# Part of the input projection moved from the indexer stage into the latents stage, between its transposes

### What is the reference?

```python
# one layer, SEQ = 2048 tokens, D_MODEL = 2048, D_IN = 3920, float32
h = rmsnorm(x, mix_norm_g[l]) * (1 + sc1) + sh1
z = h @ w_in[l]
cq, ckv, k_idx, w_idx, mq, mk, mv, mo, mi, mf = jnp.split(z, split_pts, axis=-1)   # 512, 256, 64, 8, 512, 512, 1024, 1024, 4, 4
att = dsa_attention(rmsnorm(cq, cq_norm_g[l]), rmsnorm(ckv, ckv_norm_g[l]), k_idx, w_idx,
                    w_uq[l], w_uk[l], w_uv[l], w_qidx[l])
hm = mlstm(mq.reshape(B, S, NH, MLSTM_QK_DIM), mk.reshape(B, S, NH, MLSTM_QK_DIM),
           mv.reshape(B, S, NH, MLSTM_V_DIM), mi + mlstm_i_b[l], mf + mlstm_f_b[l])
...
# the indexer, inside dsa_attention, per block of 128 queries
q_idx = (cq @ w_qidx).reshape(B, S, N_IDX_HEADS, IDX_DIM)          # 8 heads of 64
isc = jax.nn.relu(jnp.einsum('bqhd,bsd->bqhs', qi, k_idx).astype(jnp.float32))
isc = jnp.einsum('bqh,bqhs->bqs', wb.astype(jnp.float32), isc)
isc = jnp.where(causal[None], isc, -jnp.inf)
_, idx = lax.top_k(isc, k_sel)                                      # k_sel = 256
```

### What does the change do?

The ring of w_in weights moves to the scope around both stages. The latents stage loads the first column block's weights and h tiles, and multiplies the first 8 of the 112 tiles of z (row tiles 0 to 7 of column block 0): half a tile of z behind the transposes of each of its 16 row tiles. ACT copies each out of PSUM, and the sync engine stores it. The loops of the stage are unrolled, and the norm of row tile t+1 (ACT) and its scaling (DVE) are issued ahead of the copies of row tile t. The indexer keeps the weights in slot 0, starts at tile 8 and shares out the other 104.

```diff
--- before.py
+++ after.py
@@ -761,11 +761,14 @@
         with ExitStack() as ictx:
             kiT=ictx.enter_context(nc.sbuf_tensor("kiT", [128, S], F32))
             wi=ictx.enter_context(nc.sbuf_tensor("w_idx", [128, TT, NIH], F32))
-            latents(nc, zt, z, cq_g, ckv_g, cqT, ckvT, kiT, wi, ident, x1, x1n)
-            indexer(nc, w_qidx, cqT, kiT, wi, bias, h_tiles, w_in, zt)
+            wz=ictx.enter_context(nc.sbuf_tensor("w_in_ring", [128, 2, KD, ZN2], F32))
+            latents(nc, zt, z, cq_g, ckv_g, cqT, ckvT, kiT, wi, ident, x1, x1n, h_tiles, w_in, wz)
+            indexer(nc, w_qidx, cqT, kiT, wi, bias, h_tiles, w_in, zt, wz)
         attention(nc, w_uq, w_uk, w_uv, cqT, ckvT, bias, ident, yt, s_col, ada_w, ada_b, mod)
 
-def latents(nc, zt, z, cq_g, ckv_g, cqT, ckvT, kiT, wi, ident, x1, x1n):
+Z0=TT//2
+
+def latents(nc, zt, z, cq_g, ckv_g, cqT, ckvT, kiT, wi, ident, x1, x1n, h_tiles, w_in, wz):
 
     NL=QR+KR
     NT=Q_TILES+KV_TILES+1
@@ -783,6 +786,13 @@
         cleared=sem("spare_rows_cleared")
         grow=sb("gain_rows", [Q_TILES+KV_TILES, 128])
         gcol=sb("gain_cols", [128, Q_TILES+KV_TILES])
+        hT=sb("hT_tiles", [128, 2, KD, 128])
+        stage=sb("z_stage", [128, 2, ZN2])
+        hT_loaded=[sem(f"hT_loaded{j}") for j in range(2)]
+        w_in_loaded=[sem(f"w_in_loaded{j}") for j in range(2)]
+        z_acc=sem("z_acc")
+        z_copied=sem("z_copied")
+        z_stored=[sem(f"z_stored{j}") for j in range(2)]
         ps=ctx.enter_context(nc.psum_tensor("lat_ps", [128, 8, 512], F32))
         loaded=[sem(f"loaded{j}") for j in range(2)]
         const_loaded=sem("const_loaded")
@@ -815,80 +825,113 @@
             sp.dma_start(grow[Q_TILES:], ckv_g.rearrange("l (k p) -> (l k) p", p=128)).then_inc(const_loaded, 16)
             with nc.allow_non_contiguous_dma(reason="short rows"):
                 sp.dma_start(wi[:], z.rearrange("(t p) n -> p t n", p=128)[:, :, Z_WI:Z_WI+NIH]).then_inc(const_loaded, 16)
-            with sp.Fori(0, TT//2) as g:
-                for j in range(2):
-                    sp.wait_ge(turned, g*2+j+1)
-                    sp.dma_start(zl[:, j, 0:NL+ID], zt[g*2+j, :, 0:NL+ID]).then_inc(loaded[j], 16)
-                    sp.dma_start(zl[:, j, NL+ID:], zt[g*2+j, :, Z_KI:Z_KI+ID]).then_inc(loaded[j], 16)
+            wv=w_in.rearrange("l (k p) n -> p (l k) n", p=128)
+            def load(t):
+                j=t%2
+                sp.dma_start(zl[:, j, 0:NL+ID], zt[t, :, 0:NL+ID]).then_inc(loaded[j], 16)
+                sp.dma_start(zl[:, j, NL+ID:], zt[t, :, Z_KI:Z_KI+ID]).then_inc(loaded[j], 16)
+            for t in range(2): load(t)
+            sp.dma_start(hT[:, 0], h_tiles[0]).then_inc(hT_loaded[0], 16)
+            for i in range(2): sp.dma_start(wz[:, 0, i*8:i*8+8],
+                    wv[:, i*8:i*8+8, ZA:ZA+ZN2]).then_inc(w_in_loaded[i], 16)
+            sp.dma_start(hT[:, 1], h_tiles[1]).then_inc(hT_loaded[1], 16)
+            for t in range(TT):
+                if t+2<TT:
+                    sp.wait_ge(turned, t+1)
+                    load(t+2)
+                if t%2:
+                    u=t//2
+                    sp.wait_ge(z_acc, u+1)
+                    if u+2<Z0: sp.dma_start(hT[:, u%2], h_tiles[u+2]).then_inc(hT_loaded[u%2], 16)
+                    sp.wait_ge(z_copied, u+1)
+                    sp.dma_start(zt[u, :, ZA:ZA+ZN2], stage[:, u%2]).then_inc(z_stored[u%2], 16)
+            for j in range(2): sp.wait_ge(z_stored[j], 16*Z0//2)
         @block.tensor
         def _(pe):
-            pe.sem_inc(turned, 2)
             pe.wait_ge(made, 3)
             pe.wait_ge(const_loaded, 48)
             nc.tensor.transpose(ps[:, 0, 0:Q_TILES+KV_TILES], grow[:],
                     ident[0:Q_TILES+KV_TILES, 0:Q_TILES+KV_TILES]).then_inc(gturned, 1)
             pe.wait_ge(gready, 1)
-            with pe.Fori(0, TT//2) as g:
-                for j in range(2):
-                    pe.wait_ge(xn_ready, g*2+j+1+1)
-                    pe.wait_ge(act_copied, g*2+1)
-                    pe.wait_ge(dve_copied, g*2+1)
-                    for k in range(NT):
-                        src=xn[:, j, k*128:(k+1)*128] if k<NT-1 else zl[:, j, NL:]
-                        t=nc.tensor.transpose(ps[:, 4*j+k//4, (k%4)*128:(k%4)*128+128], src, ident[:])
-                    t.then_inc(turned, 1)
+            for t in range(TT):
+                j, u=t%2, t//2
+                pe.wait_ge(xn_ready, t+1)
+                if t>=2:
+                    pe.wait_ge(act_copied, t-1)
+                    pe.wait_ge(dve_copied, t-1)
+                for k in range(NT):
+                    src=xn[:, j, k*128:(k+1)*128] if k<NT-1 else zl[:, j, NL:]
+                    m=nc.tensor.transpose(ps[:, 4*j+k//4, (k%4)*128:(k%4)*128+128], src, ident[:])
+                m.then_inc(turned, 1)
+
+                if j==0:
+                    pe.wait_ge(hT_loaded[u%2], u//2*16+16)
+                    if u>=2: pe.wait_ge(z_copied, u-1)
+                if u==0: pe.wait_ge(w_in_loaded[j], 16)
+                for k in range(j*8, j*8+8):
+                    m=nc.tensor.matmul(ps[:, 2+4*(u%2), 0:ZN2], hT[:, u%2, k], wz[:, 0, k], start=(k==0),
+                            stop=(k==KD-1))
+                if j: m.then_inc(z_acc, 1)
         @block.scalar
         def _(act):
             nc.scalar.preload_act_table_set(LN_EXP)
-            act.sem_inc(act_copied, 1)
-            act.sem_inc(rs_ready, 1)
             act.wait_ge(made, 3)
             act.wait_ge(gready, 1)
-            with act.Fori(0, TT//2) as g:
-                for j in range(2):
-                    act.wait_ge(loaded[j], g*32+32)
-                    act.wait_ge(rs_ready, g*2+1)
-                    nc.scalar.activation(junk[:, j, 0:QR], zl[:, j, 0:QR], ACT.Square, scale=float(QR)**-0.5,
-                            accum_out=ss[:, j, 0:1]).then_inc(ss_ready, 1)
-                    nc.scalar.activation(junk[:, j, QR:], zl[:, j, QR:NL], ACT.Square, scale=float(KR)**-0.5,
-                            accum_out=ss[:, j, 1:2]).then_inc(ss_ready, 1)
-                    act.wait_ge(ss_ready, g*4+j*2+2)
-                    nc.scalar.activation(ss[:, j], ss[:, j], ACT.Ln, bias=eps[:]).then_inc(ln_ready, 1)
-                    act.wait_ge(ln_ready, g*2+j+1)
-                    act.wait_ge(xn_ready, g*2+1)
-                    nc.scalar.activation(rs[:, j], ss[:, j], ACT.Exp, scale=-0.5).then_inc(rs_ready, 1)
-                    act.wait_ge(turned, g*2+j+1+2)
-                    for k in range(Q_TILES):
-                        t=nc.scalar.activation(cqT[:, k, bass.ds(g*256+j*128, 128)], ps[:, 4*j, k*128:k*128+128],
-                                ACT.Copy, scale=gcol[:, k:k+1])
-                    t.then_inc(act_copied, 1)
+            def norm(t):
+                j=t%2
+                act.wait_ge(loaded[j], t//2*32+32)
+                nc.scalar.activation(junk[:, j, 0:QR], zl[:, j, 0:QR], ACT.Square, scale=float(QR)**-0.5,
+                        accum_out=ss[:, j, 0:1]).then_inc(ss_ready, 1)
+                nc.scalar.activation(junk[:, j, QR:], zl[:, j, QR:NL], ACT.Square, scale=float(KR)**-0.5,
+                        accum_out=ss[:, j, 1:2]).then_inc(ss_ready, 1)
+                act.wait_ge(ss_ready, t*2+2)
+                nc.scalar.activation(ss[:, j], ss[:, j], ACT.Ln, bias=eps[:]).then_inc(ln_ready, 1)
+                act.wait_ge(ln_ready, t+1)
+                if t>=2: act.wait_ge(xn_ready, t-1)
+                nc.scalar.activation(rs[:, j], ss[:, j], ACT.Exp, scale=-0.5).then_inc(rs_ready, 1)
+            norm(0)
+            for t in range(TT):
+                j=t%2
+                if t+1<TT: norm(t+1)
+                act.wait_ge(turned, t+1)
+                for k in range(Q_TILES):
+                    m=nc.scalar.activation(cqT[:, k, t*128:(t+1)*128], ps[:, 4*j, k*128:k*128+128], ACT.Copy,
+                            scale=gcol[:, k:k+1])
+                m.then_inc(act_copied, 1)
+                if j:
+                    u=t//2
+                    act.wait_ge(z_acc, u+1)
+                    if u>=2: act.wait_ge(z_stored[u%2], u//2*16)
+                    nc.scalar.copy(stage[:, u%2], ps[:, 2+4*(u%2), 0:ZN2]).then_inc(z_copied, 1)
         @block.vector
         def _(dve):
-            dve.sem_inc(dve_copied, 1)
-            dve.sem_inc(xn_ready, 1)
             dve.wait_ge(gturned, 1)
             nc.vector.tensor_copy(gcol[:], ps[:, 0, 0:Q_TILES+KV_TILES]).then_inc(gready, 1)
             dve.wait_ge(const_loaded, 48)
             nc.vector.tensor_scalar(wi[:], wi[:], float(NIH)**-0.5*float(ID)**-0.5, None,
                     ALU.mult).then_inc(wi_ready, 1)
             dve.wait_ge(gready, 1)
-            with dve.Fori(0, TT//2) as g:
-                for j in range(2):
-                    dve.wait_ge(rs_ready, g*2+j+1+1)
-                    dve.wait_ge(turned, g*2+j+1)
-                    dve.wait_ge(loaded[j], g*32+32)
```

(44 more changed lines are left out.)

### What did one profiled run look like?

How to read it: one execution, slowest core, us unless ns; L and a number is a source line. 1 busy time by engine, 2 the same in 40 slices (tenths; PEclk the granted TensorE clock), 3 DMA queues, 4 the chain that set the end, 5 groups by cost and what they waited for, 6 DMA issues and landing times. The chain is left out here.

```text
span 6468.5 us, 72815 instructions
## 1 busy us (share of the span) xinstructions
PE 5941.5 (92%) x23539; PEld 2908.6 (45%) x23539; DVE 2322.3 (36%) x5654; ACT 1188.9 (18%) x2717; POOL 1208.8 (19%) x1181
## 2 busy tenths in 40 slices
PE   7995999999999899898777999996999999999992
PEld 1553455555454466566564444443333333333330
DVE  0301568776787444344462212212111111111112
ACT  0302111111211033233352111111101011010102
POOL 0000000000000389888400000000111111111110
PEclk9997999999999999999898999998999999999996
DMA  6522433233322322222155211214867566887676
GB/s 255 172 66 60 143 116 111 87 124 117 109 87 95 105 87 84 89 81 91 39 179 191 78 65 65 78 58 165 296 230 272 181 231 241 306 317 280 241 266 260
DMA packets 314574, 990.10 MB, mean 153 GB/s; under 512 B 35080, under 2 KB 136302, under 8 KB 263182
## 3 DMA queue, kind: packets, MB, share of 16 engines
q1 hardware_dynamic: 267552, 822.72, 34.8%
q0 software_dynamic: 42544, 157.05, 8.6%
q10 hardware_dynamic: 4160, 6.91, 0.3%
HBM read 825.88 MB, written 160.71 MB: 153 GB/s over the span
## 5 line engine op out<-in xcount | busy, mean ns | idle before, releaser
L1010 PE MATMUL idx_ps<-idx_w_in_ring,idx_hT_tiles 128*128 128x440 f32 x3584 | 1348.6, 535 | 0.7 <-DMA idx_hT_tiles<-h_tiles 0.7
L2045 PE MATMUL ex_ps<-ex_w_gate_up,ex_xT 128*64 128x512 f32 x5248 | 1152.9, 595 | 37.8 <-DMA ex_w_gate_up<-in_w_gate_up_dram 35.5
L1010 PEld LDWEIGHTS idx_ps<-idx_w_in_ring,idx_hT_tiles 128*128 128x128 f32 x3584 | 674.8, 190 | 662.5 <-issue 660.3
L1678 PE MATMUL op_ps<-op_w_out,op_yT 128*128 128x512 f32 x2048 | 902.5, 595 | 11.5 <-issue 9.2
L2045 PEld LDWEIGHTS ex_ps<-ex_w_gate_up,ex_xT 128*64 128x64 f32 x5248 | 369.4, 137 | 761.5 <-issue 699.6
L1099 DVE TENSOR_SCALAR_CACHE_REDUCE idx_equal<-idx_isc,idx_threshold_bits 128x384 bf16<-128x384 f32 (+13 forms) x434 | 642.0, 1479 | 15.5
L1678 PEld LDWEIGHTS op_ps<-op_w_out,op_yT 128*128 128x128 f32 x2048 | 381.5, 190 | 454.4 <-issue 451.9
L2061 PE MATMUL ex_ps<-ex_w_down,ex_actT 128*64 128x512 f32 x2624 | 580.3, 594 | 5.2 <-issue 3.2
L2114 DVE TENSOR_TENSOR ex_gate_sig<-ex_ps,ex_sigmoid 128x256 f32<-128x256 f32 x82 | 34.8, 425 | 1107.9 <-ACT ex_sigmoid L2085 1107.9
L1231 POOL TENSOR_SCALAR att_ada_w_ring<-att_ada_w_ring,silu_c 128x512 f32<-128x512 f32 x256 | 397.5, 1562 | 37.4 <-DMA att_ada_w_ring<-in_ada_w_dram 33.0
L312 PE MATMUL in_acc<-in_w_in_ring,in_hT 128*128 128x420 f32 x1024 | 365.9, 519 | 3.1 <-DMA in_w_in_ring<-in_w_in_dram 3.1
(11 more groups left out here) (326 smaller groups left out, 5318.6 us busy)
## 6 DMA issues: line engine op xcount, KB each, us to landing
ex_w_gate_up<-in_w_gate_up_dram SPq DMA_DIRECT2D x256, 1024.0 KB, 12.6
ex_w_down<-in_w_down_dram SPq DMA_DIRECT2D x128, 1024.0 KB, 7.9
idx_hT_tiles<-h_tiles SPq DMA_DIRECT2D x114, 1024.0 KB, 5.2
att_ada_w_ring<-in_ada_w_dram POOLq DMA_DIRECT2D x128, 512.0 KB, 4.1
mod_ada_w_ring<-in_ada_w_dram SPq DMA_DIRECT2D x8, 4096.0 KB, 25.1
idx_w_in_ring<-in_w_in_dram SPq DMA_DIRECT2D x7, 3520.0 KB, 14.9
z<-idx_z_stage SPq DMA_DIRECT2D x112, 220.0 KB, 5.2
in_w_in_ring<-in_x_dram SPq DMA_DIRECT2D x16, 1024.0 KB, 7.9
```

Source lines behind the costliest of these rows:

```text
L1010: t=nc.tensor.matmul(ps[:, Z_BANK+j, 0:ZN2], hT[:, j, k], wz[:, cb%2, k], start=(k==0), stop=(k==KD-1))
L1678: m=nc.tensor.matmul(ps[:, n], yT[:, j, k], w[:, k, n*512:(n+1)*512], start=(k==0), stop=(k==KD-1))
L2045: m=nc.tensor.matmul(ps[g*64:(g+1)*64, GU].rearrange("p (u c) -> p u c", u=2), xT[:, j, k, h*64:(h+1)*64], w[:, :, g], start=(k==0), stop= ...
```

### How long did it take before?

| | us |
|---|---|
| median of 3 runs | 6463.23 (6462.46 to 6465.07) |
| the profiled execution's own time | 6470.3 |
| its span in the trace | 6468.5 |

### Faster or slower?

Run time went down by 1.2%.

The kernel got faster. Its median is 6385.58 us (6374.19 to 6394.77, 4 runs) beside 6462.84 us (6460.49 to 6465.07, 4 runs) of the kernel before. The ratio of the runs is 0.9875, with a 95% interval of 0.9863 to 0.9888, which is about 81 us (72 to 89). The two medians by themselves are 77 us apart, which lies inside that interval. The forecast was 63 us. By the ratio the kernel takes 6462.84 x 0.9875 = 6382 us, 1 us under the low end of the forecast range of 6383 to 6422 us; the median of 6385.58 us lies just inside it. So the size was missed by a little, and the direction was right.

What follows compares the result with a forecast made beforehand. PE was taken to bound the indexer and the chain over the engines the latents. The sum -94.5 - 5.7 + 29.5 + 8 = -63 us gave 6400 us, range 6383 to 6422 us, with chance 0.95 of faster.

Steps and rivals of the forecast that it cites:

- the term for the latents: Latents stage: moved products add 29.5 us over the row tiles, plus 8 us for waiting at the start and the last store.
- the indexer is bound by PE and gives back the whole price of the tiles: Indexer: PE busy 149.3 of 150 us, so removing 8 tiles at 11.8 us saves 94.5 us, nearly all reaching the end.
- wait and slow start: Start of the indexer: the 3.7 us wait for w_in weights and about 2 us of ramp go away.
- the clock would be full in the latents: Latents: long stretches of matmuls bring full clock instead of 0.50, so half a tile of z costs 5.9 us.
- The way to a slower kernel: Latents: gaps keep the clock at 0.50, adding 134 us instead of 29.5, about 6505 us; chance of slower 0.03.
- The price of a row tile in the latents: Latents: half a tile of z (5.9 us) plus seven transposes (1.3 us) make 7.2 us each, 115 us in all.
- The start: Start of the latents: first weights and h, 2.8 MB before the first product, add about 4 us of waiting.
- The tail: End of the latents: the last store of z adds about 4 us before the barrier.
- nothing else moves: Stages outside latents and indexer: the sum held no term for them, so 0 us of change.

### Why the prediction had the direction and fell short in size

The main cause is shown. Eight of 112 tiles of the projection z left the indexer, where PE is busy 149.3 of 150 us in a stretch behind its start, and went into the latents stage, where PE had been busy 24.4 of 84 us at half clock. The indexer became 100 to 103 us shorter and the latents stage 32 to 33 us longer, in each of three pairs of traces. With the norm one tile ahead alone, and no products moved, the kernel gained about 35 us (6459.68 to 6424.01 us, ratio 0.9946) and the latents stage 27 us. With the products moved and the norm in its turn, the kernel gained about 43 us (6459.68 to 6413.88 us, ratio 0.9933) and the latents stage was 160.3 us long instead of 130.7. So of the 67 to 70 us that the two stages gave, about 40 are the moved products and 27 to 30 the norm ahead. In the 27 us the unrolled loop is not told apart from the norm; from PE's waits in the kernel before, 4.05 us at a turn of the loop and 3.68 us within one, its share is estimated at 3 us.

The forecast was a sum over these two stages alone: 100.2 us off the indexer, 37.5 us onto the latents, 63 us in all. The step that failed is that every other stage was put at no change, without a reason. The measured gain is 81 us by the ratio (72 to 89) and 77 us by the medians; the two stages gave 70, 67 and 67 us in three pairs of traces, and 5, 10 and 22 us more came from stages whose code did not change. The second miss is the term for the latents, forecast at 37.5 us and measured at 32.4 us.

Point by point:

- That the indexer is bound by PE and gives back the whole price of the tiles: right. DVE kept its slack; at the end of the stage it was done 7 us ahead of the last copy, as forecast. The price was put at 11.8 us a tile from the spacing of the last ones. Over the stage the busy time of PE for the products of z fell by 97.6 us, 12.2 us a tile. With 5.7 us of wait and slow start, 100.2 us were forecast for the stage and 100 to 103 measured.
- That the clock would be full in the latents: right. It was 1.00 over the 99.5 us behind the first half tile. The way to a slower kernel, a clock that stays at 0.50, did not come about. With the norm in its turn, which leaves seven pauses of 3 us of PE, the clock did fall behind four of them and came back within the next half tile of z (mean 0.93).
- The price of a row tile in the latents, 7.2 us: too high. It measured 6.67 us, because the seven transposes take 0.77 us between products and not the 1.3 us estimated. Over 15 row tiles that is 8 us.
- The start, put at 4 us of waiting: too low. The first product came 7.1 us late, waiting for weights, and its half tile took 8.1 us at a clock that was rising, so the first row tile took 16.8 us, 5.6 us more than forecast with its wait.
- The tail, put at 4 us for the last store: too high. The barrier came 3.6 us behind PE's last product; before, it came 2.0 us behind the last transpose. So the store cost 1.6 us.
- These three, and 0.6 us less at the very start, add up to what was measured: the change made the latents stage 32.4 us longer in the first pair, where 37.5 were forecast.
- That nothing else moves: wrong, and this is the larger miss. Attention was 7.8, 8.4 and 7.8 us shorter in the three pairs; the experts changed by +2.0, -1.6 and -10.7 us. Over all stages outside the latents and the indexer PE was idle 12, 8 and 10 us less, and its busy time for the same instructions changed by +7, -2 and -12 us with the clock that it was granted. The range, which ended 17 us below the forecast, left too little room for both.

Part of the shorter attention comes with the moved products. PE was idle in that stage for 77.5 to 79.2 us in the three traces of the kernel before, 77.8 us with the norm ahead only, 75.0 us with the products only, and 72.0 to 74.3 us in the three of the change. Most of that is a shorter wait for weights, at seven places of the stage (2.6, 3.5 and 4.0 us in the pairs); the first of them, at the stage's start, took 12.4 to 12.6 us in the kernel before and 10.9 to 11.0 us in the change. Why the weights come sooner stays open. It is not the order of the first loads of the stage: in the kernel before GpSimd issues its first load 0.02 us ahead of the sync engine's and in the change 0.38 us behind it, but with the norm ahead only it does so 0.39 us behind it too, and the waits for these weights add up to 38.6 us as before. The other part is the busy time of PE, 2.9, 4.7 and 2.4 us less in the pairs. It goes with the granted clock of the stage, 0.960 to 0.966 in the kernel before and 0.965 to 0.972 in the change. That clock scatters in one and the same kernel by as much, so three pairs do not show that the change raises it.

The Trainium skill, in "TensorE: Matmul & The Clock Gate", Part 1, says that the slow one of TensorE's two clocks, 1.2 and 2.4 GHz, is the default state, and that activity releases it. The traces agree: 0.50 in the whole latents stage before, 1.00 once products ran behind the transposes.

### What carries over to other kernels?

Work for the engine that bounds the kernel gains most where that engine is idle: find a short stage with an idle TensorE beside a long one that is full, and compare what a piece of work costs in each. Here a tile cost 12.2 us in one and 7.5 us net in the other (60 us / 8), partly because the filling also doubled the clock for the transposes (seven of them took 0.77 us instead of about 1.8). Check that the other engines' chain runs ahead. With products between, each link that stays in line stops the bounding engine too: 30 us here, of which 20 were the pauses and 9 the slower clock behind some of them. And when a change shifts all later stages, leave room in the range for stages that it does not touch.

### What did the runs show of the hardware?

- With transposes alone the granted clock stayed at 0.50: over 85.7 us in the kernel before (PE busy 24.4 of 84 us), and over 58.5 us with the norm ahead, where they came faster (busy 28.0 us). Between float32 products the same six transposes ran in 0.82 us instead of 1.51. The Trainium skill, in "TensorE: Matmul & The Clock Gate", Part 4, says that full clock does not engage for transposes, as they don't count as activity in the same way. The first two stretches agree; the third shows that transposes run at full clock when products around them have brought it.
- Of seven pauses of 2.98 us, each followed by seven transposes, with 13.6 to 16.5 us of work between two pauses, four were followed by a clock of 0.50 (a half tile of z took 6.7 to 8.3 us instead of 6.07) and three were not. The mean over 129 us was 0.93.
- PE's busy time for the same 4496 instructions of attention was 883 to 894 us in eight traces, and its product with the granted clock 857 to 860 us.
- Stages with the same code differ between traces of one kernel by up to 8 us of 970 (attention) and 11 us of 1915 (experts), while latents and indexer came back within 0.2 us for the change.
